# Value rows of tile 0: 21 of 128 added between the one-hot groups, or all 128 behind them

## The edit

In the one-hot stage no value row is added and none is gathered; the eight rows gathered ahead of it stay in their slots. All 128 rows of tile 0 are added after the last group. The second accumulator `odd`, whose place in memory holds `pickT` during the stage, is first written at row 1, not at row 22.

```diff
-        W_STEP = 3
-        W_ROWS = WG // W_STEP
...
-                if g % W_STEP == W_STEP - 1 and g // W_STEP >= 1:
-                    gather(NG * COLS + SLOTS + g // W_STEP - 1)
-            for n in range(NG * COLS + SLOTS + WG // W_STEP - 1, 2 * NG * COLS):
+            for n in range(NG * COLS + SLOTS, 2 * NG * COLS):
                 gather(n)
...
-                start = W_ROWS if t == 0 else 0
-                if k == start + 1:
+                if k == 1:
                     V.tensor_scalar(odd, row, w, None, ALU.mult).then_inc(row_used, 1)
                     return
-                to = odd if k > start and (k - start) % 2 else xs[:, t, :]
+                to = odd if k % 2 else xs[:, t, :]
                 if k:
-                    dve.wait_ge(row_used, n if k <= start else n - 1)
+                    dve.wait_ge(row_used, n if k == 1 else n - 1)
                 V.scalar_tensor_tensor(to, row, w, to, ALU.mult, ALU.add).then_inc(row_used, 1)
...
                 if g:
                     apply_mix(g - 1)
-                if g % W_STEP == W_STEP - 1:
-                    accumulate(0, g // W_STEP)
             apply_mix(WG - 1)
-            for k in range(W_ROWS, COLS):
+            for k in range(COLS):
                 accumulate(0, k)
```

## The program it belongs to

```python
def peer(h, w_q, sub_k1, sub_k2, u, v):          # 512 tokens, D = 1024
    ...                                          # eidx, gate: 128 experts a token and their softmax
    def chunk_fn(args):
        hx, ex, gx = args
        act = jax.nn.gelu(jnp.einsum('td,thkd->thk', hx, u[ex]))
        return jnp.einsum('thk,thkd->td', (gx.astype(act.dtype) * act), v[ex])
...
x = x + peer(rmsnorm(x, g_ffn[i]), ...)
x = x + jax.nn.sigmoid(rmsnorm(x, g_ple[i]) @ w_ple_gate[i]) * (p[i] @ w_ple[i])
return rmsnorm(x, g_final)
```

## The kernel as it stood

| what | before |
|---|---|
| time, median of 3 (lowest to highest) | 2058.59 us (2058.02 to 2058.7) |
| the profiled execution: time, span | 2061.99 us, 2060.2 us |
| its granted TensorE clock, mean | 0.894 |
| TensorE, VectorE, GpSimd busy | 1796.7, 1135.1, 714.9 us |
| longest wait of the tail's gate matmuls (L1271) for VectorE (L879) | 55.4 us |
| share of the chain that ended last: PE, DVE, DMA | 47%, 23%, 21% |

### One profiled run, no edit

One profiled execution on the slowest core, in us unless ns is written; L12 is line 12 of the kernel. 1 busy time (PEld: TensorE's weight loads), 2 busy tenths in 40 slices (PEclk: granted clock), 3 DMA queues, 4 the chain that ended last, 5 costly groups with the idle time before them and its releaser, 6 DMA issues.

```text
span 2060.2 us, 16973 instructions
## 1 busy us (share of the span) xinstructions
PE 1796.7 (87%) x6042; PEld 1109.1 (54%) x6042; DVE 1135.1 (55%) x2425; ACT 239.2 (12%) x600; POOL 714.9 (35%) x714
## 2 busy tenths in 40 slices
PE   7978989899989699999999697777999960899976
PEld 3455444344465458888888586665444430344432
DVE  0013444301019779979999824888666559863011
ACT  2103333300010202111110110000000000100012
POOL 0002445300001454453434513776554447651000
PEclk9976687999999899999999798555999985999998
DMA  5221000022255699999999982112999999997410
GB/s 192 82 102 41 1 0 0 1 81 72 92 199 190 264 409 360 409 409 375 392 374 382 349 319 101 62 61 85 400 409 409 415 408 400 387 408 278 154 59 20
DMA packets 129664, 471.32 MB, mean 229 GB/s; under 512 B 14459, under 2 KB 15483, under 8 KB 129324
## 3 DMA queue, kind: packets, MB, share of 16 engines
q0 software_dynamic: 73728, 268.47, 33.6%
q1 hardware_dynamic: 55852, 201.77, 26.6%
HBM read 466.99 MB, written 3.19 MB: 228 GB/s over the span
## 4 chain that ended last, share of the span: by engine, by line
PE 47%; DVE 23%; DMA 21%; issue 3%; POOL 3%; ACT 1%; SPq 1%; DVEq 0%; ACTq 0%; POOLq 0%
DMA arena<-in_v,eidx 12%; PE psum L1344 10%; DMA arena<-in_u,eidx 8%; DVE arena L911 7%; PE psum L1176 5%; PE psum L1323 5%; PE psum L1066 4%; PE psum L1335 4%; PE psum L1146 3%; PE psum L1271 3%; PE psum L1118 3%; DVE arena L934 3%; PE psum L1183 3%; POOL arena L453 2%; PE psum L1224 2%
## 5 line engine op out<-in xcount | busy, mean ns | idle before, releaser
L1323 PE MATMUL psum<-arena 128*128 128x256 f32 x2048 | 445.9, 381 | 23.0 <-ACT arena L616 22.3
L1344 PE MATMUL psum<-arena 128*128 128x512 f32 x1024 | 445.0, 598 | 17.0 <-DMA arena<-in_vd 16.3
L453 POOL DMA_INDIRECT arena<-in_u,eidx x256 | 245.4, 958 | 549.4 <-DVE eidx L846 256.1
L1323 PEld LDWEIGHTS psum<-arena 128*128 128x128 f32 x2048 | 391.9, 192 | 76.5 <-issue 23.1
L934 DVE SCALAR_TENSOR_TENSOR arena<-arena,wts 128x1024 f32<-128x1024 f32 x254 | 324.8, 1288 | 130.7 <-DMA arena<-in_v,eidx 130.6
L453 POOL DMA_INDIRECT arena<-in_v,eidx x256 | 275.0, 1074 | 213.2 <-DVE arena L934 169.6
L1344 PEld LDWEIGHTS psum<-arena 128*128 128x128 f32 x1024 | 196.5, 192 | 263.9 <-issue 245.8
L911 DVE CUSTOM_DVE_ANT_0 arena<-psum,arena 128x1024 f32<-128x1024 f32 x256 | 302.7, 1222 | 51.8 <-DMA arena<-in_u,eidx 49.2
L435 POOL TENSOR_SCALAR arena<-arena 128x256 f32<-128x256 f32 (+4 forms) x128 | 105.9, 846 | 286.4 <-DVE arena L713 216.6
L1335 PE MATMUL psum<-arena 128*128 128x128 f32 x512 | 121.9, 414 | 54.9 <-DVE arena L1001 35.8
L1335 PEld LDWEIGHTS psum<-arena 128*128 128x128 f32 x512 | 106.3, 308 | 70.6 <-DVE arena L1001 59.9
(11 more groups left out here) (172 smaller groups left out, 1447.8 us busy)
## 6 DMA issues: line engine op xcount, KB each, us to landing
arena<-in_ut SPq DMA_DIRECT2D x128, 512.0 KB, 6.8
arena<-in_vd SPq DMA_DIRECT2D x128, 512.0 KB, 6.8
arena<-in_wpack SPq DMA_DIRECT2D x97, 512.0 KB, 4.2
arena<-in_u,eidx POOLq DMA_INDIRECT x256, 10.3
arena<-in_v,eidx POOLq DMA_INDIRECT x256, 14.2
arena<-in_w_pg SPq DMA_DIRECT2D x1, 4096.0 KB, 17.4
arena<-in_x SPq DMA_DIRECT2D x4, 512.0 KB, 4.9
arena<-bias_rows SPq DMA_DIRECT2D x8, 256.0 KB, 5.4
```

The lines of the kernel that those rows point to most:

```text
L453: G.indirect_dma_start(out=slots[n % SLOTS], out_offset=None, in_=a["v"] if values else a["u"], in_offset=bass.IndirectOffsetOnAxis(ap=eid ...
L1323: last = T.matmul(ps[6 + c % 2][:, 0:DT].rearrange("p (t n) -> p t n", t=TILES - NG), u[:, k * P:(k + 1) * P], h2D[:, :, k, :], start=(k = ...
L1344: last = T.matmul(ps[BANK + 2 * t + h], mixed[:, c, t * P:(t + 1) * P], v[:, h * HALF:(h + 1) * HALF], start=(c == 0), stop=(c == CHUNKS - 1))
```

## Forecast, written ahead of the run

It took the VectorE, GpSimd, TensorE chain to bound the one-hot stage and full DMA the value stage up to the gate matmuls: 26 us of gathers less 19 us saved, +7 us, so 2065 us, between 2047 and 2071.

## On the chip

About level: a run takes 0.33% more time than it did.

The changed kernel took 2066.44 us (median of 14 runs, 2060.7 to 2072.8) beside 2060.41 us of the kernel before (14 runs, 2057.81 to 2063.15): ratio 1.0033, 95% interval 1.0022 to 1.0044. It is slower, by 0.33%, 6 to 7 us. The profiled execution took 2064.72 us with a span of 2062.9 us.

A forecast was written before the change was run, and what follows sets the result against it.

The forecast's parts named there:

- What the one-hot stage saves: One-hot stage without value rows: about 17 us saved, plus 2 to 4 us for the clock, some 19 us in all.
- the chain: One-hot hand-over between TensorE, VectorE and GpSimd: two groups need about 4.93 us, 2.47 a group against 2.74 with rows.
- the clock's: One-hot stage: busier TensorE may get its full clock somewhat more often than at 0.57, adding 2 to 4 us of saving.
- What the moved gathers cost: Value stage, DMA already at 409 GB/s: 20 more gathers of 0.524 MB each cost 26 us.
- this lies on the path: Dense value product stops after block 70 until VectorE, behind row 60 of tile 1, turns tile 0 over; the 26 us count.
- What lies behind the stop: From tile 0's gate matmuls to the end: about 303 us, with the same work as before.
- The sum: Whole kernel: gathers' cost less the one-hot stage's saving, 26 - 19 = +7 us.
- The strongest rival: One-hot stage mostly at full clock: pair of groups 3.9 us, some 50 us saved, about 2035 us; chance of faster 0.22.

## Afterwards

### Why the prediction was right: 23 us saved where VectorE held the groups, 27 us paid where DMA was full

The main cause: 20 gathers, 10.5 MB, were moved from the one-hot stage, where DMA had room (64 GB/s), into the value stage, where it moved 409 GB/s and had none. The stretch from the first dense value matmul to the gate matmuls of tile 0 grew from 321.3 to 348.2 us; with 20 gathers left out of the changed kernel, and all adds kept, it was 321.6 us again and the kernel took 2039.77 us, 27 us less. Against these 27 us stood the 23 us that the one-hot stage became shorter, 177.4 to 154.3 us.

- **What the one-hot stage saves.** The prediction took two groups for one turn of the chain VectorE, GpSimd, TensorE, VectorE, 4.93 us at the half clock, and so 17 us off the stage, with 2 to 4 us more for a clock that is full more often: 19 us. Measured were 23.1 us. The chain was right: in the changed kernel most pairs of groups took 4.97 us, 2.49 us a group beside 2.74 before, and 64 x 0.25 = 16 us. The term that was too small is the clock's, by an estimate from the rows: 23.1 - 16 = 7 us. 14 of the 64 groups had their matmuls in 1.13 us, at the full clock of 2.4 GHz, and behind such a group the next started after 2.05 us and not 2.49, which is 14 x 0.44 = 6 us. The mean granted clock of the stage rose from 0.59 to 0.67. No run changed the clock by itself.
- **That the adds, not the gathers, held the stage.** With a row add put back behind every third group of the changed kernel, and no gather, the stage took 177.5 us, as before the change, and the kernel 2087.75 us.
- **What the moved gathers cost.** 20 x 0.524 MB / 409 GB/s = 26 us was predicted, 26.9 us measured. Ahead of the long stop of TensorE the adds cost nothing: with 20 rows there gathered and not added the kernel took 2066.54 us, 1.0019 of the kernel before where the change had 1.0033, and VectorE's wait for gathered rows grew by 21 us instead.
- **What is open: the pace in the stop.** The prediction puts the price down to bytes alone. But the stretch grew by longer stops of TensorE, 15.1 + 11.9 us, so the price of a row is its price in a stop. In the short one VectorE still waited for gathered rows. In the long one VectorE added a row each 1.28 us without a gap, GpSimd issued a gather each 1.27 us, and DMA moved 410 GB/s, which is 1.28 us a row. The three are level, and no run took adds or gathers alone away in the long stop; whether the bytes or VectorE's adds set the price there is not shown.
- **That this lies on the path.** The prediction had TensorE stop in the dense value product until VectorE, behind row 60 of tile 1, has made the input of tile 0's gate matmuls. It does: with that point moved 20 rows forward and nothing else changed the kernel took 2042.59 us and the longest wait there fell from 70.5 to 44.2 us. What lies behind the stop took 302.6 us before the change, 304.1 us after it and 303.9 us with the point moved.
- **The sum.** Predicted was +7 us. The profiled pair shows -23.1 + 26.9 = +3.8 us from the two terms; with the small differences outside them the spans differ by 2.7 us, and the medians of 14 runs each by 0.33%, 6 to 7 us. That the sum met the medians so closely while a term was 4 us off is in part luck: single executions of the changed kernel lie between 2060.7 us, with a mean clock of 0.901, and 2072.8 us, with 0.892.
- **The other side.** The strongest rival, that the clock would be full for most of the stage and the time 2035 us, did not happen: the stage's mean clock of 0.67 is still nearer to the half clock, and 14 of 64 groups ran wholly at the full one.

The Trainium skill, "TensorE: Matmul & The Clock Gate", section "What's actually happening", says that the clock is throttled by default and that TensorE's recent activity releases it. The rows agree in direction: with TensorE's idle time before the one-hot matmuls down from 54.9 to 40.5 us the mean clock of the stage rose from 0.59 to 0.67. They also show that the full clock came and went: groups of 1.13 us lie between groups of nearly 2 us.

### What to carry to other kernels

A transfer costs by where it runs: the same 20 gathers were free in a stage at 64 GB/s and cost 1.3 us each in a stage at 409 GB/s, so work for a full resource can be worth hiding in an earlier stage even where its companion work slows that stage down; here it saved 27 us and cost 23. Before trading, price both stages by the engine that ends the wait in each, and find the point that hands the time on; here it was one call placed behind a row count, and moving that call by 20 rows was worth 24 us, more than three times the change itself.

### What the runs showed of the hardware

While TensorE took its stream, gathered rows were added at 2.05 us each; once it stopped, at 1.27 us each, with the whole of DMA at 409 and 397 GB/s. The row adds of the kernel before (L934) in two windows: window, us, VectorE busy (x), clock, DMA share, GB/s:

```profile
1450.00:1600.00 150.00, 93.03 (x73) 1.00 1.03 409
1718.00:1756.00 38.00, 37.91 (x30) 0.50 1.02 397
```

150 us / 73 rows = 2.05 us, 38 us / 30 rows = 1.27 us. The stopped stream's share went to the gathers. A row left out ahead of the stop leaves one row less for the stop, and so was worth 1.3 us and not 2.05 us. A single row add takes 1.28 us too, and VectorE was busy for 37.91 of the 38 us, so the 1.27 us are as much its pace as that of DMA. The Trainium skill, "DMA: Bandwidth & Descriptors", section "Queues, rings and completion order", says that each DMA engine goes round the queues that have work, packet by packet; the traces agree in so far as gathers and stream ran side by side, and the gathers took up what the stream left once it stopped. The same page, section "Where 436 GB/s comes from", has about 358 GB/s, half of a stack's 716, as what binds a core's transfers between HBM and SBUF; here one core at work moved 403 GB/s over the 321.3 us from the first dense value matmul to the gate matmuls, nearly all of it read from HBM, so the measured number was the one to count with.
